# Another order of the tasks that stand beside an indexer's score loop

## The diff under test

The lists of positions are written anew. In block 0 the norm of tile 4 moves to the end and that of tile 5 into block 1, which gets a list of its own. In blocks 2 to 7 the two halves of a tile's transposition no longer stand at neighbouring positions: a pair of query products, or an empty position, stands between them; the head weights "W" and the norm before them have a position each, and the first group of a mask stands one place earlier. Three smaller edits go with it: GpSimd issues the load of the query weights one input tile sooner, the input tile 4 is loaded only after both halves of those weights, and the end of the recurrence's stage waits neither for the last stores of its output nor for GpSimd; the next stage's queue waits for the stores instead.

```diff
@@ -402,16 +402,21 @@
             r = 4 * b
             if b == 0:
                 l = [[("T", 0, 0)], [("T", 0, 1), ("N", 2, 0)], [("T", 1, 0), ("S", 2, 0)], [("T", 1, 1), ("N", 3, 0)], [("W", 0, 0)], [("K", 0, 0)],
-                     [("T", 2, 0), ("S", 3, 0)], [("T", 2, 1), ("N", 4, 0)], [("K", 1, 0)], [("T", 3, 0)], [("T", 3, 1), ("S", 4, 0), ("N", 5, 0)],
-                     [("K", 2, 0)], [("K", 3, 0)], [("I", 0, q) for q in range(4)], [("I", 0, q) for q in range(4, 8)]]
+                     [("T", 2, 0), ("S", 3, 0)], [("T", 2, 1)], [("K", 1, 0)], [("T", 3, 0)], [("T", 3, 1)],
+                     [("K", 2, 0)], [("K", 3, 0)], [("I", 0, q) for q in range(4)], [("I", 0, q) for q in range(4, 8)], [("N", 4, 0), ("S", 4, 0)]]
+            elif b == 1:
+                l = [[("T", 4, 0)], [("T", 4, 1), ("N", 5, 0)], [("N", 6, 0), ("S", 5, 0)], [("W", 1, 0)], [("K", 4, 0), ("S", 6, 0)],
+                     [("T", 5, 0)], [("T", 5, 1)], [("N", 7, 0), ("I", 1, 0), ("I", 1, 1)], [("I", 1, 2), ("I", 1, 3)], [("K", 5, 0), ("S", 7, 0)],
+                     [("T", 6, 0)], [("T", 6, 1)], [("N", 8, 0), ("I", 1, 4), ("I", 1, 5)], [("I", 1, 6), ("I", 1, 7)], [("K", 6, 0), ("S", 8, 0)],
+                     [("T", 7, 0)], [("T", 7, 1)], [("N", 9, 0), ("K", 7, 0)]]
             else:
-                l = [[("T", r, 0), ("S", r + 1, 0)], [("T", r, 1)], [("N", r + 2, 0), ("W", b, 0)], [("K", r, 0), ("S", r + 2, 0)],
-                     [("T", r + 1, 0)], [("T", r + 1, 1)], [("N", r + 3, 0), ("I", b, 0), ("I", b, 1)], [("I", b, 2), ("I", b, 3)], [("K", r + 1, 0), ("S", r + 3, 0)],
-                     [("T", r + 2, 0)], [("T", r + 2, 1)], [("N", r + 4, 0), ("I", b, 4), ("I", b, 5)], [("I", b, 6), ("I", b, 7)], [("K", r + 2, 0), ("S", r + 4, 0)],
-                     [("T", r + 3, 0)], [("T", r + 3, 1)], [("N", r + 5, 0), ("K", r + 3, 0)]]
+                l = [[("T", r, 0), ("S", r + 1, 0)], [("T", r, 1)], [("N", r + 2, 0)], [("W", b, 0)], [("K", r, 0), ("S", r + 2, 0)],
+                     [("T", r + 1, 0)], [("I", b, 0), ("I", b, 1)], [("T", r + 1, 1), ("N", r + 3, 0)], [("I", b, 2), ("I", b, 3)], [("K", r + 1, 0), ("S", r + 3, 0)],
+                     [("T", r + 2, 0)], [("I", b, 4), ("I", b, 5)], [("T", r + 2, 1), ("N", r + 4, 0)], [("I", b, 6), ("I", b, 7)], [("K", r + 2, 0), ("S", r + 4, 0)],
+                     [("T", r + 3, 0)], [], [("T", r + 3, 1), ("N", r + 5, 0)], [("K", r + 3, 0)]]
             if b >= 3:
                 for g in range(len(mask_groups(b - 3))):
-                    l.insert((4, 10, 16)[g], [("M", b - 3, g)])
+                    l.insert((3, 10, 16)[g], [("M", b - 3, g)])
             tasks.append([[k for k in pos if k[0] not in "NS" or k[1] < NT] for pos in l])
         tasks.append([[("M", 5, g)] for g in range(3)])
         TPOS, PPOS, ACT_N, DVE_N = {}, {}, {}, {}
@@ -446,7 +451,6 @@
             pool.dma_start(out=kbias_b[:, :], in_=keybias[0:1, :].partition_broadcast(128), max_dma_last_dim=4096).then_inc(kb_in, 16)
             pool.wait_ge(g_in, 16)
             pool.wait_ge(x_in[1], 16)
-            pool.wait_ge(x_in[2], 16)
             wload(Wiq[0], w_in, C_IQ, 512, iq_in[0])
             wload(Wiq[1], w_in, C_IQ + 512, 512, iq_in[1])
             for i in range(8):
@@ -475,7 +479,7 @@
                     elif s == 4 or s == 5:
                         sp.wait_ge(nst, s - 3)
                         if s == 4:
-                            sp.wait_ge(iq_in[0], 16)
+                            sp.wait_ge(iq_in[1], 16)
                     elif s >= 6:
                         sp.wait_ge(nst, s - 1)
                     sp.dma_start(out=xst[xslot(s)], in_=xs[tile_of[s] * 128:(tile_of[s] + 1) * 128, :]).then_inc(x_in[xslot(s)], 16)
@@ -1179,7 +1183,7 @@
         run_act()
         run_dve()
         run_pool()
-        barrier([(y_out[0], 64), (y_out[1], 64)])
+        barrier([], (pe, act, dve, sp))
         es.close()
 
     stage_hgrn()
@@ -1266,6 +1270,8 @@
 
         def run_sp():
             brow(gQ_b[:, :], qnorm[0:1, :], gain_in)
+            for sem_y in y_stored:
+                sp.wait_ge(sem_y, 64)
             load_maskT(0, 0, MB0[3])
             for B in range(2, 8 * NP + 3):
                 if B < 8 * NP:
```

## The program it belongs to

```python
xn = rms_norm(x, norm_mix)                 # x: (2, 4096, 2048)
proj = xn @ w_in                           # 8272 columns
(hq, hf, hi, hg, aq, ak, av, iq, ik, iw) = jnp.split(proj, SPLIT_POINTS, axis=-1)
y_h = hgrn2_group(hq, hf, hi, hg, lb, onorm)
# indexer of dsa_group: 16 heads of 64
logits = jnp.einsum('bthd,bsd->bths', iq, ik)
idx_score = jnp.einsum('bth,bths->bts', iw / 32, jax.nn.relu(logits))
sel = lax.top_k(where(s <= t, idx_score, -inf), 256)
y_a = softmax attention of aq over the selected ak, av     # 8 heads of 128
h = x + concatenate([y_h, y_a]) @ w_out
h = h + memory_cross_attention(rms_norm(h, norm_cross), rms_norm(mem, mem_norm), ...)
h = h + square(relu(rms_norm(h, norm_mlp) @ w_up)) @ w_down
```

## The kernel as it stood

| what | before |
|---|---|
| median of 3 timed runs | 3161.94 us (3156.43 to 3325.2) |
| the profiled execution | 3156.72 us, span 3155.2 us |
| cores in it | 3132.5 to 3155.2 us, granted clock 0.969 to 0.976 |
| busy share of the span: TensorE (PE), VectorE (DVE), ScalarE (ACT), GpSimd (POOL) | 90%, 49%, 42%, 11% |
| PE busy in 100 to 200 us stretches: 200 to 300, 300 to 400, 400 to 500, 500 to 600 us | 70.48, 75.26, 76.96, 77.33 us of 100 |
| DVE busy in the same | 67.26, 74.77, 83.11, 82.41 us |
| ACT busy in the same | 59.49, 68.80, 75.69, 73.87 us |
| PE busy from 700 to 800 us | 97.81 us |

### Its profile

One profiled execution on the slowest core, in us unless ns is written; L12 is line 12 of the kernel. 1 busy time (PEld: TensorE's weight loads), 2 busy tenths in 40 slices (PEclk: granted clock), 3 DMA queues, 4 the chain that ended last, 5 costly groups with the idle time before them and its releaser, 6 DMA issues.

```text
span 3155.2 us, 54359 instructions; the slowest of 8 cores (3132.5 to 3155.2 us)
## 1 busy us (share of the span) xinstructions
PE 2833.9 (90%) x18232; PEld 1497.8 (47%) x18232; DVE 1556.3 (49%) x2805; ACT 1312.9 (42%) x2943; POOL 333.9 (11%) x347
## 2 busy tenths in 40 slices
PE   2667777899999999799999999898799999999999
PEld 2444343345555555456565655444344444444444
DVE  2467788537756776334343333326424435243445
ACT  2455767864444444346555555316421111211110
POOL 1211111012223222100000000000000100001000
PEclk7898999999999999899999999999999999999999
DMA  9434221363128312375535442682354453635443
GB/s 184 122 101 108 81 81 54 94 143 81 59 97 139 82 60 72 106 174 125 138 100 140 133 138 98 186 153 41 59 80 76 67 94 54 104 57 83 78 70 118
DMA packets 181690, 317.78 MB, mean 101 GB/s; under 512 B 25520, under 2 KB 126768, under 8 KB 174000
## 3 DMA queue, kind: packets, MB, share of 16 engines
q0 software_dynamic: 119776, 117.87, 25.5%
q1 hardware_dynamic: 61648, 196.43, 18.5%
HBM read 395.98 MB, written 36.18 MB: 137 GB/s over the span
## 4 chain that ended last, share of the span: by engine, by line
PE 71%; ACT 10%; DVE 9%; issue 5%; DMA 3%; ACTq 0%; DVEq 0%; another core or an unknown queue 0%; SPq 0%; POOL 0%; POOLq 0%
PE ps L222 46%; PE ps L1333 14%; PE fr_lg L560 3%; DMA Wh<-w_in 2%; PE fr_sm L572 2%; ACT R L636 2%; DVE A L1094 2%; PE ps L1397 2%; DVE Wh L296 2%; PE ps L1384 2%; DVE X L643 1%; ACT X L596 1%; ACT lf L970 1%; ACT ptb L1471 1%; ACT junkh L960 1%
## 5 line engine op out<-in xcount | busy, mean ns | idle before, releaser
L222 PE MATMUL ps<-Wh,Wh 128*128 128x512 bf16 x3584 | 781.6, 380 | 4.0 <-ACT Wh L1935 1.8
L222 PEld LDWEIGHTS ps<-Wh,Wh 128*128 128x128 bf16 x3584 | 351.4, 98 | 427.9 <-issue 10.3
L1333 PE MATMUL ps<-Wh,X 128*128 128x512 bf16 x2016 | 474.1, 380 | 22.3 <-DVE knp L1499 21.7
L2138 DVE TENSOR_TENSOR X<-ps,X 128x512 f32<-128x512 f32 x256 | 176.6, 691 | 474.6 <-PE ps L222 443.5
L222 PE MATMUL ps<-Wh,X 128*128 128x512 bf16 (+1 forms) x1824 | 362.0, 352 | 11.1 <-ACT V L1448 5.5
L1975 ACT ACTIVATE hx<-ps 128x512 f32<-128x512 f32 x128 | 76.4, 597 | 691.0 <-PE ps L222 691.0
L636 ACT ACTIVATE R<-fr_lg,absw 128x1024 bf16<-128x1024 f32 (+1 forms) x320 | 308.8, 1032 | 56.8 <-PE fr_lg L560 54.5
L222 PE MATMUL ps<-X,Wh 128*128 128x128 bf16 (+1 forms) x2048 | 291.0, 299 | 17.6 <-ACT kk L951 17.6
L1544 DVE TENSOR_TENSOR ptm<-ptb,maskT 128x512 bf16<-128x512 bf16 x288 | 122.2, 425 | 342.2 <-ACT ptb L1471 336.3
L1333 PEld LDWEIGHTS ps<-Wh,X 128*128 128x128 bf16 x2016 | 187.2, 98 | 213.1 <-issue 30.4
L222 PEld LDWEIGHTS ps<-Wh,X 128*128 128x128 bf16 x1824 | 176.2, 99 | 162.2 <-issue 16.0
(11 more groups left out here) (229 smaller groups left out, 3072.4 us busy)
## 6 DMA issues: line engine op xcount, KB each, us to landing
X<-xnTs SPq DMA_DIRECT2D x48, 2048.0 KB, 9.1
Wh<-w_down POOLq DMA_DIRECT2D x64, 512.0 KB, 11.3
xst<-xs SPq DMA_DIRECT2D x30, 1024.0 KB, 6.0
Wh<-w_in POOLq DMA_DIRECT2D x8, 2048.0 KB, 24.5
xnTs<-xr SPq DMA_DIRECT2D x32, 512.0 KB, 6.8
Wh<-w_up POOLq DMA_DIRECT2D x8, 2048.0 KB, 24.1
Wu<-w_up POOLq DMA_DIRECT2D x8, 2048.0 KB, 24.1
Wh<-w_in POOLq DMA_DIRECT2D x12, 1024.0 KB, 15.8
```

Of the source, the lines that this page charges most:

```text
L222: i = pe.matmul(ps, lhs(c), rhs(c), start=(c == 0), stop=(c == n - 1))
L1333: m = pe.matmul(bank(G)[:, :], x[:, G % 4, c, :], w[:, c, :], start=(c == 0), stop=(c == KC - 1))
L2138: dve.tensor_tensor(out=hres[qt][:, n * 512:(n + 1) * 512], in0=ps[3 + d % 3][:, :], in1=hres[qt][:, n * 512:(n + 1) * 512], op=ALU.add).t ...
```

## On the chip

Run time went up by 1.0%.

The kernel became slower: 3193.18 us (median of 5 runs, 3190.41 to 3641.33) against 3161.94 us. The ratio is 1.0104, with a 95% interval of 1.0068 to 1.0139, which is about 33 us.

A forecast was written before the change was run, and what follows sets the result against it. The prediction took the order in which three in-order engines wait for each other to bound the front. Gains of 14, 4 and 2 us sum to 20 from some 3159, so 3139, shaded to 3142 us, range 3118 to 3166.

The forecast's parts named there:

- The order bounds the front, and the largest wait that the change touches is that of the transposes for the copy that empties their bank: Front, 200 to 600 us: no engine full, three in-order engines wait for each other; 60.6 us idle before transposes ended with that copy.
- the relu's existing wait: Front: score matmuls already waited 53.6 us for ScalarE's relu; a TensorE that comes sooner will wait there instead.
- 14 us from splitting the transposes: Front: a query product between the halves gives the copy two positions of time; a third to a half of 35 us.
- what was within reach: Transposes' wait for the copy: blocks 0 and 1 keep their order, leaving some 35 of 60.6 us.
- 4 us from the start: Start: query weights land perhaps 10 us sooner, but tile 4 lands later, its norm right before its transposes; 4 us.
- the forecast's two terms: The gains counted at the start, 4 us, and at the end of the recurrence, 2 us.
- 2 us from the stage end: End of the recurrence: 2.47 us lie between the last store's issue and the next stage's first load; 2 us counted.
- The way to a slower end: Front: later norms and two more positions per block delay keys, relu and bisection fall behind; 15 us more, 3174 us.

## Looking back

### Why the prediction was wrong

**The main cause.** Moving ScalarE's row norms to positions where TensorE has only eight transposes, or nothing, beside them cost about 81 us: the changed kernel runs at 1.0104 of the kernel before, and with nothing but those norms put back beside the products, the head weights and the last key at 0.9847 (3110.35 us); the difference is 0.0257 of 3160 us, give or take 14 us by the two intervals. This is against the best places measured; against the old ones it is less, as moving two norms of each block from the first to the second pair of products gained 13 us by itself. The reverse test agrees: the kernel before with only three norms of each block moved to the second transposes runs at 1.0219 (3225.13 us in the profiled run). The rest of the change is a gain, and the norms turned it into a loss of 33 us.

The mechanism is in the profile. All engines walk one list in order, and the logits have two buffers, so TensorE can be only two heads ahead of the relu. A norm waits for the transposes that free its buffer. Standing at their very position, it makes ScalarE wait for them with relu work ready (52.8 us for 17 norms from 200 to 600 us, against 29.2 us before), then holds back the relu for its own 2.7 us while TensorE, whose 0.61 us of transposes are over, has nothing to do. Later ScalarE stands without work in front of the query products that it has to copy into `qz`: 45.5 us for 10 copies, against 29.5 us before and 5.5 us with the norms beside those products. The score matmuls pay for it: their wait for the relu went from 53.6 to 115.2 us.

**The order bounds the front, and the largest wait that the change touches is that of the transposes for the copy that empties their bank.** The first half held: no engine was full, and order alone moved the time from 3110 to 3225 us. The second half is the step that failed. The sum priced that one wait and looked for what else the order changes only at the relu's existing wait. It had no term for the norms, which the change moves in blocks 2 to 7, away from the work that TensorE does beside them; that term measured 81 us against the same lists with the norms beside products.

**14 us from splitting the transposes.** The direction was right and the size was not. With the norms beside the products, the new lists of blocks 2 to 7 in the kernel before took 3113.45 us, a gain of 47 us. But the copy gave little of it: from the first to the last score matmul, in the median of the cores, the transposes' wait for the copy fell only from 52.8 to 45.0 us, while the wait for the mask copy went from 15.6 us to none and ScalarE's waits at the copies into `qz` from 39.7 to 10.6 us. Some 13 us of the 47 come from a norm move that is in these lists too, the one from the first to the second pair of products, which alone gave 0.9958. The forecast's count of what was within reach, some 35 of 60.6 us, was not right either. Blocks 0 and 1 hold 17.2 us of it, which leaves 43.4. Of the four tiles of a block, the first keeps its halves at neighbouring positions and its wait (23.5 us before, 23.6 after). The two tiles with products between their halves went from 5.5 and 6.5 us to 0.1 and 1.3, and the tile with an empty position between them from 11.1 to 12.2 us. The Trainium skill, in "Perfetto Trace Analysis", section "Matmuls", advises to rotate groups through different PSUM banks, so that emptying one overlaps the next group's matmuls. This kernel has one bank for transposes and one for products, and the new lists alternate the two in more places: between the halves of two tiles, and between each mask group and the next tile's transposes. The trace agrees at just these places, where the waits fell from 12.0 to 1.4 us and from 15.6 us to none.

**4 us from the start.** The forecast had the query weights land 10 us sooner, with tile 4 landing later. The second half of the weights did land 11 us sooner in the median of the cores (61.1 instead of 72.2 us), and the first score matmul came 14 us sooner. The profile shows a second reason: tile 4's norm and scaling no longer stand ahead of the copies of block 0's last keys, and TensorE's wait for these copies up to the first score went from 30.4 to 1.6 us on the profiled cores. But the start, measured together with the stage end and without the new lists of blocks 2 to 7, gave 1.0002 (0.9991 to 1.0014), 3158.19 us beside 3157.13 us, where the forecast's two terms make 6 us. Tile 4's late load makes its norm and transposes wait. Tile 6 is requested at 73.9 us instead of 67.0 (median of the cores), tile 8 at 92.1 instead of 94.1 and tile 10 at 117.8 instead of 118.2, so the blocks after it run at the pace of the tiles. The term was named with the right catch, and the catch took all of it.

**2 us from the stage end.** The gap between the last store and the next load shrank from 2.47 to 0.65 us, as forecast. The time from the last score to the issue of the last store was 650.5 us before and 653.7 us after (median of the cores), but the cores of the kernel before alone range from 644.0 to 654.1 us, so a gain of 2 us can't be told in the total.

**The way to a slower end.** The forecast did name later norms and longer lists as the strongest risk, at 3174 us, through late keys and a bisection that falls behind. The sign was right and the mechanism was not: VectorE waited more, not less (159.0 to 203.8 us between the first and the last score matmul, median of the cores), so it was not short of time. The kernels with the longer lists but well-placed norms are the fastest of all, at 3110.35 and 3113.45 us.

### What to carry to other kernels

When engines walk one list in order and share shallow buffers, price each task by what the other engines do at the same position: a long task of ScalarE belongs beside long work of TensorE, and, by the 13 us that this pairing gave with nothing else changed, best beside the very work whose result ScalarE takes next. An order change has to be read for every task that moves, not for the wait that it aims at. A start that gets to work sooner is worth only as much as the loads behind it also come sooner.

### What the runs showed of the hardware

In these traces the granted TensorE clock falls where TensorE waits more, so a bad order costs twice. Busy time by stretch, for the kernel before, the changed kernel and then the one with its norms put back beside products (stretch: length, busy us and count of PE, PEld, DVE, ACT, POOL, then granted clock, DMA share, GB/s):

```profile
200.00:600.00 400.00, 300.02 (x2209) 160.62 (x2210) 307.55 (x425) 277.84 (x326) 57.85 (x82) 0.92 0.33 94
```

```profile
200.00:600.00 400.00, 286.25 (x2086) 159.93 (x2087) 280.67 (x396) 253.33 (x295) 58.56 (x82) 0.87 0.28 75
...
1300.00:3100.00 1800.00, 1712.60 (x10542) 896.56 (x10541) 696.76 (x1432) 628.64 (x1959) 90.51 (x102) 0.99 0.49 102
```

```profile
200.00:600.00 400.00, 325.04 (x2293) 166.06 (x2291) 298.21 (x403) 318.19 (x364) 47.91 (x67) 0.94 0.35 94
...
1300.00:3100.00 1800.00, 1733.32 (x10518) 899.34 (x10517) 712.68 (x1434) 606.25 (x1866) 83.30 (x99) 0.99 0.48 102
```

From 200 to 600 us the granted clock was 0.87 of full speed in the changed kernel, 0.92 in the kernel before and 0.94 with the norms put back: a mixture of its two levels, 1.2 and 2.4 GHz, in which the kernel with more idle TensorE time has more of the lower. One score matmul took 407 ns before, 416 ns in the changed kernel and 395 ns with the norms put back, in the mean there:

```profile
L560 PE MATMUL fr_lg<-kidxT,qz 128*128 128x512 bf16 x407 | 135.6, 407 | 40.7 <-ACT R L636 37.9 <-issue 0.9
```

```profile
L564 PE MATMUL fr_lg<-kidxT,qz 128*128 128x512 bf16 x368 | 124.7, 416 | 85.8 <-ACT R L640 84.1 <-issue 0.6
```

```profile
L564 PE MATMUL fr_lg<-kidxT,qz 128*128 128x512 bf16 x491 | 157.7, 395 | 35.8 <-ACT R L640 33.4 <-issue 0.6
```

Between the first and the last score matmul both kernels execute the same TensorE instructions (3140 on either profiled core), and the changed one is busy for 22 us longer over them. From 1300 to 3100 us, with TensorE busy over 95% of the time, the clock is 0.99 in both of the last two. The Trainium skill says in "TensorE: Matmul & The Clock Gate", section "What's actually happening", that the throttled state is the default and activity releases it; the trace agrees, with 0.87, 0.92 and 0.94 in the order of the engine's idle time.
